# Prompt attention on one Trainium2 core: the scaling of the selected branch's probabilities moves from VectorE to ScalarE

## The chip, the cores and the metric

The kernel runs on one core of a Trainium2 chip (trn2). The metric is the time of one execution on the device, in microseconds (us). Five engines work side by side, each through its own list of instructions in order: TensorE (PE; its weight loads are listed as PEld), VectorE (DVE), ScalarE (ACT), GpSimd (POOL) and SyncE (SP, which issues DMAs here). They wait for each other by semaphores.

## The reference

One layer of a hybrid decoder step: a projection, an mLSTM mixer, an NSA attention mixer with three branches, a merge, and a SwiGLU network; for a prompt of 1024 tokens and for 8 samples of 4 tokens. The change touches the attention of the prompt. For a block of 128 query rows it is, cut to what matters:

```python
s_s = jnp.einsum('btgid,bgtnpd->btginp', qg, kg).astype(f32) * scale - sl[..., None] * dist_s[:, :, :, None]
p_s = masked_softmax(s_s.reshape(B, T, G, I, n_sel * SLC_BLOCK), mask_s).reshape(B, T, G, I, n_sel, SLC_BLOCK)
o_s = jnp.einsum('btginp,bgtnpd->btgid', p_s.astype(vg.dtype), vg)
...
o = gg[..., 0:1] * o_c + gg[..., 1:2] * o_s + gg[..., 2:3] * o_w
```

`o_c` is the compressed branch, `o_s` the selected one, `o_w` the sliding window. A prompt of 1024 tokens has 16 blocks of 64 keys and 16 are selected, so the selected branch sees every key up to the query. 8 heads in 2 groups of 4 share keys and values within a group.

## The kernel before

The program is five stages, one after the other; the change lies in the third, `stage_nsa_prompt`. It works on 16 **batches**: two groups of heads times eight blocks of 128 query rows, `qt` going 0 to 7 in the first group and 7 to 0 in the second. I number the batches 0 to 15, so batches 6 to 9 are the widest. A batch has `(qt + 1) * 128` selected keys (128 to 1024), up to 640 window keys and 63 compressed ones, for each of its 4 heads (`u`, four to a batch).

Scores and probabilities of a head lie in a buffer `scores` with 128 query rows and all three branches side by side. What is done with them, and where:

- TensorE makes scores (`scores_slc`, L1847 and L1849; `scores_win_cmp`, L1862 to L1865).
- VectorE adds the distance bias and takes the row maximum (`biased_slc` L1987, `biased_win_cmp` L1998 and L2000).
- ScalarE takes the exponent and the row sums (`exp_slc` L1920, `exp_win_cmp` L1928).
- For two heads at a time VectorE makes `row_factor`, the branch gate divided by the row sum (`factors`, L2015 and L2016), **and scales the selected probabilities of these two heads by it (L2027)**. GpSimd scales the window and compressed ones (L1799, L1804).
- The scaled probabilities are cut into **tiles** of 128 keys. For each tile TensorE transposes four heads into PSUM (`turn`, L1879, three banks in rotation), ScalarE copies the result rounded to `probsT_h` (`high_part`, L1939), VectorE makes the remainder `probsT_l` (`low_part`, L2033), and TensorE multiplies both with the values (`pv`, L1894 and L1896).

Two batches overlap: while the tiles of batch b go through, the scores of batch b + 1 are made. Each engine's order is written out by the same rules. `steps_at(b, n)` spreads eight steps (s = 0 to 7; even: selected scores of a head, odd: its window and compressed ones) over the first three quarters of the batch's tiles n. VectorE calls `factors` for the first two heads of batch b + 1 right after step 5, and for the last two at tile `factors_at(b)`, four tiles before the batch's end or later. The order within a tile differs between the engines: VectorE does the tile's steps first and its `low_part` after them, then, at `factors_at`, the factors; ScalarE does `high_part` first and the steps after it.

The first transposition of a batch waits until all four heads have their selected probabilities scaled:

```python
if n == 0:
    pe.wait_ge(s_slc, HG * (b + 1))
```

and transposition x waits for the low part x - 3, which frees its bank.

Of the kernel before, what the change touches and what calls it, by code (L numbers as in the profile page):

```python
# [23 lines left out]
P = 128  # L24
# [1655 lines left out]
def stage_nsa_prompt(k):  # L1680
# [67 lines left out]
    def factors_at(b):  # L1748

        count = first_tile[b + 1] - first_tile[b]  # L1750
        return max((2 * HG - 1) * count * 3 // (8 * HG) + 1, count - 4)
# [23 lines left out]
    with nc.Block() as block:  # L1775
# [137 lines left out]
        @block.scalar  # L1913
        def _(act):
            def exp_slc(u):
                b, i = u // HG, u % HG
                keys = (batches[b][1] + 1) * P
                s = s_buf[u % NS]
                act.wait_ge(s_ta, u + 1)
                act.activation(s[:, 0:keys], s[:, 0:keys], ACT.Exp, bias=top[:, u % NS, 0:1], scale=-1.0,  # L1920
                               accum_out=sums[b % 2][:, i:i + 1]).then_inc(s_ea, 1)

            def exp_win_cmp(u):
                b, i = u // HG, u % HG
                s = s_buf[u % NS]
                act.wait_ge(s_tb, u + 1)
                for br, (a, m) in ((WINB, (SEQ, min(batches[b][1] + 1, WT) * P)), (CMP, (SEQ + LW, NCB))):
                    ins = act.activation(s[:, a:a + m], s[:, a:a + m], ACT.Exp, bias=top[:, u % NS, br:br + 1], scale=-1.0,  # L1928
                                         accum_out=sums[b % 2][:, br * HG + i:br * HG + i + 1])
                ins.then_inc(s_eb, 1)  # L1930

            def high_part(x):
                b, n, (_, _, _, m) = tiles[x]
                act.wait_ge(s_turn, x + 1)
                if x == 4:
                    act.wait_ge(s_vl, 3 * NG)
                if x >= NPT:
                    act.wait_ge(s_pv, x - NPT + 1)
                act.copy(pt_h[x % NPT][0:m, :], ps[0:m, 4 + x % NTB, :]).then_inc(s_ph, 1)  # L1939

            def out_part(b):
                g, _ = batches[b]
                act.wait_ge(s_pv, first_tile[b + 1])
                if b:
                    act.wait_ge(s_out, b)
                act.copy(part[own_rows(g), :], ps[other_rows(g), 7, :]).then_inc(s_part, 1)

            def value_high(n):
                src, h, _ = value_parts(VALUES[n])
                act.copy(h, src).then_inc(s_vh, 1)  # L1950

            value_high(0)
            for u in range(HG):
                exp_slc(u)
                exp_win_cmp(u)
                if u:
                    value_high(u)
            value_high(4)
            value_high(5)
            for x, (b, n, _) in enumerate(tiles):  # L1960
                high_part(x)
                if b and n == LAG - 1:
                    out_part(b - 1)
                for s in steps_at(b, n):
                    u = (b + 1) * HG + s // 2
                    (exp_win_cmp if s % 2 else exp_slc)(u)
            out_part(NBAT - 1)

        @block.vector
        def _(dve):  # L1970
            link = Chain(dve, s_chain)

            def room(u):
                b = u // HG
                if b >= 2:
                    dve.wait_ge(s_turn, first_tile[b - 1])

            def biased_slc(u):

                b, h = u // HG, batches[u // HG][0] * HG + u % HG  # L1980
                keys = (batches[b][1] + 1) * P
                room(u)
                if u == HG:
                    dve.wait_ge(k.states_stored, 48)
                dve.wait_ge(s_a, u + 1)
                two = ps[:, 0:2, :].rearrange("p a n -> p (a n)")
                dve.tensor_tensor_reduce(s_buf[u % NS][:, 0:keys], two[:, 0:keys], k.dist[:, SEQ - keys:SEQ], -SLOPES[h],  # L1987
                                         -3 * NEG, ALU.add, ALU.min, top[:, u % NS, 0:1]).then_inc(s_ta, 1)

            def biased_win_cmp(u):  # L1990

                b, h = u // HG, batches[u // HG][0] * HG + u % HG
                qt = batches[b][1]
                win = min(qt + 1, WT) * P
                s = s_buf[u % NS]
                dve.wait_ge(s_b, u + 1)
                two = ps[:, 2:4, :].rearrange("p a n -> p (a n)")
                dve.tensor_tensor_reduce(s[:, SEQ:SEQ + win], two[:, 0:win], k.dist[:, SEQ + LW - win:SEQ + LW], -SLOPES[h],  # L1998
                                         -3 * NEG, ALU.add, ALU.min, top[:, u % NS, 1:2])
                dve.tensor_tensor_reduce(s[:, SEQ + LW:SEQ + LW + NCB], ps[:, 3, P:P + NCB],  # L2000
                                         k.dist[:, SEQ + LW + 56 - 8 * qt:][:, 0:NCB], -SLOPES[h], -3 * NEG, ALU.add, ALU.min,
                                         top[:, u % NS, 2:3]).then_inc(s_tb, 1)

            def factors(u):

                b, i = u // HG, u % HG
                g, qt = batches[b]
                f = factor[b % 2][:].rearrange("p (b i) -> p i b", i=HG)[:, i - 1:i + 1, :]
                total = sums[b % 2][:].rearrange("p (b i) -> p i b", i=HG)[:, i - 1:i + 1, :]
                dve.wait_ge(s_ea, u + 1)  # L2010
                dve.wait_ge(s_eb, u + 1)
                if u >= 2 * HG:
                    dve.wait_ge(s_win, u + 1 - 2 * HG)
                    dve.wait_ge(s_cmp, u + 1 - 2 * HG)
                link(dve.reciprocal(f, total))  # L2015
                ins = dve.tensor_tensor(f, f, k.gates[:, qt, g * HG + i - 1:g * HG + i + 1, :], ALU.mult)  # L2016
                if qt == 0:

                    link(ins)
                    ins = dve.tensor_scalar(f[:, :, CMP:], f[:, :, CMP:], k.has_cmp[:], None, ALU.mult)  # L2020
                ins.then_inc(s_fac, 1)
                dve.wait_ge(s_fac, u // 2 + 1)
                keys = (qt + 1) * P
                for v in (u - 1, u):
                    c = v % HG
                    s = s_buf[v % NS]
                    dve.tensor_scalar(s[:, 0:keys], s[:, 0:keys], factor[b % 2][:, c:c + 1], None, ALU.mult)\  # L2027
                       .then_inc(s_slc, 1)

            def low_part(x):  # L2030
                b, n, (_, _, _, m) = tiles[x]
                dve.wait_ge(s_ph, x + 1)
                dve.tensor_tensor(pt_l[x % NPT][0:m, :], ps[0:m, 4 + x % NTB, :], pt_h[x % NPT][0:m, :].bitcast(F32),  # L2033
                                  ALU.subtract).then_inc(s_pl, 1)

            def out_sum(b):
                g, qt = batches[b]
                own = own_rows(g)
                dve.wait_ge(s_part, b + 1)
                dve.tensor_tensor(k.bT[own, :, qt * P:(qt + 1) * P], ps[own, 7, :].rearrange("p (i q) -> p i q", i=HG),  # L2040
                                  part[own, :].rearrange("p (i q) -> p i q", i=HG), ALU.add).then_inc(s_out, 1)

            def value_low(n):
                src, h, l = value_parts(VALUES[n])
                dve.wait_ge(s_vh, n + 1)
                dve.tensor_tensor(l, src, h.bitcast(F32), ALU.subtract).then_inc(s_vl, 1)

            for u in range(HG):
                biased_slc(u)
                biased_win_cmp(u)  # L2050
            factors(1)
            factors(3)
            for n in range(NG + 1):
                value_low(n)
            for x, (b, n, _) in enumerate(tiles):
                if 1 <= x <= NG + 1:
                    value_low(NG + x)
                for s in steps_at(b, n):
                    u = (b + 1) * HG + s // 2
                    (biased_win_cmp if s % 2 else biased_slc)(u)  # L2060
                    if s == 5:
                        factors(u - 1)
                low_part(x)
                if b and n == LAG - 1:
                    out_sum(b - 1)
                if n == factors_at(b) and b + 1 < NBAT:
                    factors((b + 2) * HG - 1)
            k.sample.fill_rows(k, dve, link)
            out_sum(NBAT - 1)
# [1770 lines left out]
```

## Time and profile before

| | |
|---|---|
| time, median of 3 runs (lowest to highest) | 2082.37 us (2080.25 to 2087.34) |
| the profiled execution's own time | 2075.24 us |
| its span, first to last instruction | 2073.2 us |
| TensorE, VectorE, ScalarE, GpSimd busy in the span | 93%, 61%, 41%, 20% |
| the prompt's attention in that span | 493 to 797 us |

Busy time is the sum of an engine's instructions, and a wait is the idle time before an instruction together with what released it. Matmuls overlap in TensorE's pipeline, so its busy share is no measure of its speed. The chain that ended last, as the profile's page gives it, covers the matmuls of the last stage only, and tells nothing of the attention stage; that one is read from its waits and its order in time.

### The profile page before, as it was taken

The numbers are of one execution on the slowest core, as the hardware profiler recorded it, in microseconds if no ns is written. First come the engines' busy times: TensorE is split into PE (matmuls) and PEld (weight loads), VectorE is DVE, ScalarE is ACT, GpSimd is POOL, SyncE is SP. The second block draws the span as 40 slices with busy tenths as digits, with TensorE's granted clock in tenths as the row PEclk, the third lists the DMA queues.
The fourth block names the chain that finished last, engine by engine and source line by source line (L and its number), as shares of the span: only waits on it lengthen the run. The fifth ranks groups of instructions, "written<-read, shape, count | busy, mean of one in ns | idle before, by whom it ended". The sixth has DMA issues, their size and how long they took to land. (4 is left out here: it accounts for less than half of the span.)

```text
span 2073.2 us, 34367 instructions
## 1 busy us (share of the span) xinstructions
PE 1935.5 (93%) x13738; PEld 1794.0 (87%) x13738; DVE 1254.3 (61%) x2239; ACT 842.8 (41%) x1693; POOL 418.5 (20%) x413
## 2 busy tenths in 40 slices
PE   6999999986898888999899999999999999999997
PEld 6999999975676664565799999999999999999997
DVE  6988864266898883504243346876666666554734
ACT  4333323355676673312232245533333333344533
POOL 2445322112655564322100002100000000000000
PEclk9999999995899998999999999999999999999999
DMA  6465541101001014444533323322222222752234
GB/s 216 121 193 169 159 148 48 42 6 41 1 1 41 1 32 167 143 153 159 172 92 96 82 79 117 104 83 73 86 75 87 78 79 83 239 176 82 84 111 139
DMA packets 212781, 210.47 MB, mean 102 GB/s; under 512 B 22902, under 2 KB 180828, under 8 KB 207311
## 3 DMA queue, kind: packets, MB, share of 16 engines
q1 hardware_dynamic: 200119, 158.22, 25.3%
q0 software_dynamic: 7104, 39.46, 5.6%
q10 hardware_dynamic: 5400, 10.61, 1.6%
q8 instruction: 109, 1.79, 0.4%
q14 instruction: 49, 0.40, 0.1%
HBM read 173.98 MB, written 38.43 MB: 102 GB/s over the span
## 5 line engine op out<-in xcount | busy, mean ns | idle before, releaser
L3601 PE MATMUL banks<-mixed_parts,ffn_w_h 128*128 128x264 f32 x2464 | 400.7, 284 | 0.0
L3601 PEld LDWEIGHTS banks<-mixed_parts,ffn_w_h 128*128 128x128 f32 x2464 | 341.7, 188 | 0.0
L3601 PE MATMUL banks<-mixed_parts,ffn_w_l 128*128 128x264 f32 x1232 | 252.7, 284 | 0.7 <-DVE x1T L3378 0.7
L3617 PE MATMUL banks<-mixed_parts,ffn_w_h 128*128 128x264 f32 x1232 | 200.5, 285 | 0.0
L3601 PEld LDWEIGHTS banks<-mixed_parts,ffn_w_l 128*128 128x128 f32 x1232 | 192.6, 188 | 0.9 <-issue 0.9
L3617 PEld LDWEIGHTS banks<-mixed_parts,ffn_w_h 128*128 128x128 f32 x1232 | 171.2, 189 | 0.0
L89 PE MATMUL banks<-fm_hT_h,fm_w_l 128*128 128x352 f32 x648 | 146.8, 335 | 1.4 <-DVE hT_l L918 1.4
L89 PE MATMUL banks<-hT_l,fm_w_h 128*128 128x352 f32 x648 | 140.0, 324 | 0.0
L89 PE MATMUL banks<-fm_hT_h,fm_w_h 128*128 128x352 f32 x648 | 139.8, 324 | 0.0
L680 POOL TENSOR_TENSOR fm_w_l<-fm_raw,fm_w_h 128x512 fp32r<-128x512 f32 x54 | 94.7, 1755 | 216.5 <-ACT fm_w_h L754 216.3
L1879 PE MATMUL banks<-ident,scores 128*128 128x128 f32 (+1 forms) x592 | 96.8, 289 | 35.6 <-DVE probsT_l L2033 22.4
L3617 PE MATMUL banks<-mixed_parts,ffn_w_l 128*128 128x264 f32 x616 | 126.5, 287 | 1.9 <-DVE mixed_parts L3321 1.9
L1799 POOL TENSOR_SCALAR scores<-scores,row_factor 128x640 f32<-128x640 f32 (+4 forms) x64 | 105.0, 1649 | 107.3 <-DVE row_factor L2016 99.9
L2033 DVE TENSOR_TENSOR probsT_l<-banks,probsT_h 128x512 fp32r<-128x512 f32 (+1 forms) x148 | 100.1, 684 | 38.9 <-ACT probsT_h L1939 37.7
L1879 PEld LDWEIGHTS banks<-ident,scores 128*128 128x128 f32 (+1 forms) x592 | 68.0, 145 | 57.1 <-DVE scores L2027 21.6
L89 PEld LDWEIGHTS banks<-hT_l,fm_w_h 128*128 128x128 f32 x648 | 111.0, 189 | 0.0
L89 PEld LDWEIGHTS banks<-fm_hT_h,fm_w_h 128*128 128x128 f32 x648 | 110.5, 189 | 0.0
L89 PEld LDWEIGHTS banks<-fm_hT_h,fm_w_l 128*128 128x128 f32 x648 | 106.7, 190 | 2.6 <-DVE hT_l L918 1.5
L3312 DVE TENSOR_TENSOR ffn_w_l<-ffn_down_raw,ffn_w_h 128x512 fp32r<-128x512 f32 (+1 forms) x110 | 69.2, 634 | 58.9 <-ACT ffn_w_h L3095 58.7
L1939 ACT CAST probsT_h<-banks 128x512 fp32r<-128x512 f32 (+1 forms) x148 | 82.3, 575 | 54.3 <-PE banks L1879 54.1
L3617 PEld LDWEIGHTS banks<-mixed_parts,ffn_w_l 128*128 128x128 f32 x616 | 96.2, 190 | 2.2 <-issue 2.1
L3095 ACT CAST ffn_w_h<-ffn_w_sums 128x512 fp32r<-128x512 f32 x88 | 54.7, 621 | 102.0 <-PE banks L3601 100.9
(541 smaller groups left out, 4329.7 us busy)
## 6 DMA issues: line engine op xcount, KB each, us to landing
ffn_raw<-in_w_ffn_in_dram SPq DMA_DIRECT2D x44, 512.0 KB, 5.0
act_copy<-ffn_act_rows SPq DMA_DIRECT2D x44, 264.0 KB, 2.2
mixed<-act_copy SPq DMA_DIRECT2D x44, 264.0 KB, 5.8
fm_raw<-in_w_in_dram SPq DMA_DIRECT2D x44, 256.0 KB, 3.0
ffn_down_raw<-in_w_ffn_out_dram SPq DMA_DIRECT2D x10, 1024.0 KB, 5.0
early_w_raw<-in_w_in_dram SPq DMA_DIRECT2D x32, 256.0 KB, 2.9
merge_raw<-in_w_in_dram SPq DMA_DIRECT2D x32, 256.0 KB, 2.9
merge_raw<-in_w_o_dram SPq DMA_DIRECT2D x32, 256.0 KB, 3.0
```

The costliest lines, as they stand in the source:

```text
L89: mm = pe.matmul(out[:, bank, 0:cols.stop - cols.start], w[:, kt, :], x[:, kd, cols], start=(first and n == 0), stop=(last and n == 2))
L680: pool.tensor_tensor(w_l[n % NSPLIT][:], raw[n % NRAW][:], w_h[n % NSPLIT][:].bitcast(F32), ALU.subtract)\
L1799: pool.tensor_scalar(s, s, factor[b % 2][:, WINB * HG + i:WINB * HG + i + 1], None, ALU.mult)\
L1879: mm = pe.transpose(ps[0:m, 4 + x % NTB, i * P:(i + 1) * P], s_buf[(b * HG + i) % NS][:, col:col + m], k.ident[:])
L1939: act.copy(pt_h[x % NPT][0:m, :], ps[0:m, 4 + x % NTB, :]).then_inc(s_ph, 1)
L2033: dve.tensor_tensor(pt_l[x % NPT][0:m, :], ps[0:m, 4 + x % NTB, :], pt_h[x % NPT][0:m, :].bitcast(F32), ALU.subtract).then_inc(s_pl, 1)
L3095: act.copy(m.part(m.f_h[g % NSLOT], g), m.weights(g)).then_inc(m.s_fh, 1)
L3312: dve.tensor_tensor(m.part(m.f_l[g % NSLOT], g), m.weights(g), m.part(m.f_h[g % NSLOT], g).bitcast(F32), ALU.subtract).then_inc(m.s_fl, 1)
L3601: mm = pe.matmul(ps[:, bank + h, 0:HC], w[:, kt, :], m.mix_r[m.cell(h, kt)][:, m.MIX[name], part, :], start=(fresh and kt == 0 and j == 0) ...
L3617: mm = pe.matmul(ps[:, 2 * j + c, 0:HC], w[g % NSLOT][:, j, :], x[:, c, :], start=(kt == 0 and n3 == 0), stop=(kt == FT - 1 and n3 == 2))
```

## The change

The two L2027 instructions leave `factors` on VectorE. ScalarE gets a function `scale_slc` that does the same multiplication, as a `Copy` activation with the factor as its scale, for two heads at a time. It stands at two places in a batch: after step 6 for the first two heads, and at tile `factors_at(b)` after that tile's high part for the last two. VectorE, before it overwrites a factor, now also waits for the scaling that read the old one.

```diff
+            def scale_slc(u):
+                b = u // HG
+                keys = (batches[b][1] + 1) * P
+                act.wait_ge(s_fac, u // 2 + 1)
+                for v in (u - 1, u):
+                    s, i = s_buf[v % NS], v % HG
+                    act.activation(s[:, 0:keys], s[:, 0:keys], ACT.Copy, scale=factor[b % 2][:, i:i + 1]).then_inc(s_slc, 1)
...
             value_high(4)
             value_high(5)
+            scale_slc(1)
+            scale_slc(3)
             for x, (b, n, _) in enumerate(tiles):
                 high_part(x)
...
                     (exp_win_cmp if s % 2 else exp_slc)(u)
+                    if s == 6:
+                        scale_slc(u - 2)
+                if n == factors_at(b) and b + 1 < NBAT:
+                    scale_slc((b + 2) * HG - 1)
...
                 if u >= 2 * HG:
+                    dve.wait_ge(s_slc, u + 1 - 2 * HG)
                     dve.wait_ge(s_win, u + 1 - 2 * HG)
...
                 ins.then_inc(s_fac, 1)
-                dve.wait_ge(s_fac, u // 2 + 1)
-                keys = (qt + 1) * P
-                for v in (u - 1, u):
-                    c = v % HG
-                    s = s_buf[v % NS]
-                    dve.tensor_scalar(s[:, 0:keys], s[:, 0:keys], factor[b % 2][:, c:c + 1], None, ALU.mult)\
-                       .then_inc(s_slc, 1)
```

On ScalarE, in batch 6 (whose steps make the scores of batch 7, with 1024 selected keys), the difference is this; `scores4` to `scores7` are the four heads' buffers, `probsT_h` the high parts:

```order
 L1920 ACTIVATE scores7_5224,row_sum1_5244<-scores7_5224,row_neg_max_5242 128x1024
+L1947 ACTIVATE scores4_5221<-scores4_5221,row_factor1_5246 128x1024
+L1947 ACTIVATE scores5_5222<-scores5_5222,row_factor1_5246 128x1024
 L1939 CAST probsT_h1_5231<-banks 128x512
 L1928 ACTIVATE scores7_5224,row_sum1_5244<-scores7_5224,row_neg_max_5242 128x640
 L1928 ACTIVATE scores7_5224,row_sum1_5244<-scores7_5224,row_neg_max_5242 128x63
 L1939 CAST probsT_h2_5232<-banks 128x512
+L1947 ACTIVATE scores6_5223<-scores6_5223,row_factor1_5246 128x1024
+L1947 ACTIVATE scores7_5224<-scores7_5224,row_factor1_5246 128x1024
 L1939 CAST probsT_h3_5233<-banks 128x512
 L1939 CAST probsT_h4_5234<-banks 128x512
```

The first new pair stands between the exponent of step 6 and the high part of tile 8, the second between the high parts of tiles 9 and 10.

On VectorE at the second of these places (tile 9 of batch 6), `probsT_l` being the low parts, the program before has:

```order
L2033 TENSOR_TENSOR probsT_l2_5238<-banks,probsT_h2_5232 128x512
L2015 RECIPROCAL row_factor1_5246<-row_sum1_5244 128x2x3
L2016 TENSOR_TENSOR row_factor1_5246<-row_factor1_5246,branch_gates_64 128x2x3
L2027 TENSOR_SCALAR scores6_5223<-scores6_5223,row_factor1_5246 128x1024
L2027 TENSOR_SCALAR scores7_5224<-scores7_5224,row_factor1_5246 128x1024
L2033 TENSOR_TENSOR probsT_l3_5239<-banks,probsT_h3_5233 128x512
```

The changed program has the same rows there without the two scalings, at other line numbers:

```order
L2041 TENSOR_TENSOR probsT_l2_5238<-banks,probsT_h2_5232 128x512
L2030 RECIPROCAL row_factor1_5246<-row_sum1_5244 128x2x3
L2031 TENSOR_TENSOR row_factor1_5246<-row_factor1_5246,branch_gates_64 128x2x3
L2041 TENSOR_TENSOR probsT_l3_5239<-banks,probsT_h3_5233 128x512
L2041 TENSOR_TENSOR probsT_l4_5240<-banks,probsT_h4_5234 128x512
L2041 TENSOR_TENSOR probsT_l5_5241<-banks,probsT_h5_5235 63x512
```

So VectorE goes from the factors straight to the low part of tile 10, whose high part now stands behind the second pair on ScalarE.

## Rows read from the trace of the kernel before

**Rows 1.** Windows view of the attention stage: length, busy time by engine, TensorE clock

```profile
core 0: us, PE busy (x) PEld busy (x) DVE busy (x) ACT busy (x) POOL busy (x), PEclk, DMA share, GB/s
493.00:797.00 304.00, 247.82 (x1400) 197.42 (x1400) 254.78 (x703) 208.71 (x555) 179.76 (x194) 0.94 0.06 18
```

**Rows 2.** Waits view, 493 to 797 us: us in total, times, longest

```profile
ACT probsT_h L1939 <- PE banks L1879: 54.1, 32, 4.7
DVE probsT_l L2033 <- ACT probsT_h L1939: 37.7, 49, 1.8
...
ACT scores L1920 <- DVE row_neg_max L1987: 27.6, 25, 2.4
...
PEld banks L1879 <- DVE scores L2027: 21.6, 13, 3.1
...
PE banks L1879 <- DVE scores L2027: 13.0, 7, 2.6
```

**Rows 3.** Groups of instructions by line: busy us, mean ns, idle before

```profile
L2027 DVE TENSOR_SCALAR scores<-scores,row_factor 128x128 f32<-128x128 f32 (+7 forms) x64 | 43.1, 718 | 1.1
L1920 ACT ACTIVATE scores<-scores,row_neg_max 128x128 f32<-128x128 f32 (+7 forms) x64 | 49.6, 775 | 27.8 <-DVE row_neg_max L1987 27.6
```

**Rows 4.** The same by form, widest and narrowest, and another `Copy` with a scale

```profile
L2027 DVE TENSOR_SCALAR scores<-scores,row_factor 128x1024 f32<-128x1024 f32 x8 | 7.8, 1021 | 0.1
L1920 ACT ACTIVATE scores<-scores,row_neg_max 128x1024 f32<-128x1024 f32 x8 | 9.2, 1152 | 7.9 <-DVE row_neg_max L1987 7.9
L1920 ACT ACTIVATE scores<-scores,row_neg_max 128x128 f32<-128x128 f32 x8 | 3.1, 394 | 0.0
L745 ACT ACTIVATE x_all<-x_all,rstd_x 128x1024 f32<-128x1024 f32 x3 | 3.2, 1135 | 0.0
```

**Rows 5.** Timeline, VectorE, batch 6, both places: start, length, instruction, x count, [idle before]

```profile
622.93 0.17 DVE L2016 TENSOR_TENSOR row_factor<-row_factor,branch_gates 128x6 f32<-128x6 f32 x1
623.14 1.96 DVE L2027 TENSOR_SCALAR scores<-scores,row_factor 128x1024 f32<-128x1024 f32 x2
625.02 0.68 DVE L2033 TENSOR_TENSOR probsT_l<-banks,probsT_h 128x512 fp32r<-128x512 f32 x1
...
631.06 0.17 DVE L2016 TENSOR_TENSOR row_factor<-row_factor,branch_gates 128x6 f32<-128x6 f32 x1
...
633.15 1.87 DVE L2033 TENSOR_TENSOR probsT_l<-banks,probsT_h 128x512 fp32r<-128x512 f32 x3
634.95 1.20 DVE L1987 CUSTOM_DVE_ANT_0 scores<-banks,distances 128x1024 f32<-128x1024 f32 x1
```

**Rows 6.** Timeline of ScalarE over the same two places

```profile
626.87 1.15 ACT L1920 ACTIVATE scores<-scores,row_neg_max 128x1024 f32<-128x1024 f32 x1 [2.32 <-DVE row_neg_max L1987]
...
628.02 0.56 ACT L1939 CAST probsT_h<-banks 128x512 fp32r<-128x512 f32 x1
...
629.64 1.53 ACT L1939 CAST probsT_h<-banks 128x512 fp32r<-128x512 f32 x3
...
634.64 0.59 ACT L1939 CAST probsT_h<-banks 128x512 fp32r<-128x512 f32 x1 [2.33 <-PE banks L1879]
```

**Rows 7.** VectorE at the second place in batches 10 and 13 (640 and 256 keys)

```profile
725.95 0.17 DVE L2016 TENSOR_TENSOR row_factor<-row_factor,branch_gates 128x6 f32<-128x6 f32 x1
...
727.63 0.68 DVE L2033 TENSOR_TENSOR probsT_l<-banks,probsT_h 128x512 fp32r<-128x512 f32 x1
...
774.65 0.17 DVE L2016 TENSOR_TENSOR row_factor<-row_factor,branch_gates 128x6 f32<-128x6 f32 x1
...
775.61 0.68 DVE L2033 TENSOR_TENSOR probsT_l<-banks,probsT_h 63x512 fp32r<-63x512 f32 x1
```

**Rows 8.** ScalarE at the first place in batch 12 (384 keys)

```profile
757.79 0.62 ACT L1920 ACTIVATE scores<-scores,row_neg_max 128x384 f32<-128x384 f32 x1 [0.61 <-DVE row_neg_max L1987]
```

**Rows 9.** Windows view at the end of batch 2: a slow stretch, and the next

```profile
532.90:536.30 3.40, 3.40 (x13) 2.92 (x12) 2.77 (x11) 2.28 (x7) 3.21 (x7) 0.50 0.00 0
536.30:549.90 13.60, 10.42 (x61) 8.13 (x59) 10.84 (x30) 9.41 (x26) 7.43 (x6) 1.00 0.01 2
```

## The prediction

> **What bounds the kernel now.** The change stays inside the prompt's attention, so I read that stage first as a whole: 304 us, in which VectorE is busy 254.8 us, TensorE 247.8, ScalarE 208.7 and GpSimd 179.8 [rows 1]. No engine is full, so the order of the waits decides. In the waits of that stage the reader is to see a ring: ScalarE waits for TensorE's transpositions (54.1 us), VectorE for ScalarE's high parts (37.7 us), and TensorE for VectorE: 21.6 and 13.0 us of that until the selected probabilities are scaled by L2027, the instructions that move [rows 2]. ScalarE also waits 27.6 us until VectorE has biased scores [rows 2]. Two of these waits are VectorE's scalings passed on, so I then read batch 6 in order of time, at the two places where pairs of scalings stand.
>
> First place (after step 5). The factors are done at 623.10, the pair takes 1.96 us, and the low part comes at 625.02, 1.92 us behind the factors [rows 5]. Behind it stand that tile's low part and the bias of step 6, and ScalarE sits idle for it: 2.32 us before the exponent at 626.87 [rows 6]. Second place (tile 9). Factors at 631.23, pair, next low part at 633.15, again 1.92 us behind [rows 5]. ScalarE had made the high parts of tiles 10 and 11 long before (the three from 629.64 on), so VectorE does three low parts without a gap and goes on to the next batch's first bias at 634.95 [rows 5, 6]. ScalarE waits 2.33 us, until the next batch's first transposition [rows 6]. From the factors on, VectorE alone sets the pace across the batch boundary.
>
> **What moves, and its price.** VectorE loses 64 scalings, 43.1 us [rows 3]. ScalarE gains 64. I price them by its exponents on the same buffers and widths, 64 for 49.6 us [rows 3]; at 1024 keys one takes 1152 ns, and another `Copy` with a column as scale takes 1135 ns for as many elements [rows 4]. The accumulator read that follows an exponent isn't needed here. ScalarE's instructions start before the one ahead has ended: three high parts take 1.53 us [rows 6], some 0.48 from start to start with 0.57 each, so I take 0.1 us off for the overlap. A pair then takes 2.10 us at 1024 keys, 1.03 at 384 and 0.82 at 256 (on the line between 1152 and 394 ns [rows 4]). VectorE's pairs held up the next instruction for 1.92 us at 1024, 1.51 at 640 and 0.79 at 256 [rows 5, 7]. The pair costs almost the same on either engine. Busy times would become VectorE 212 and ScalarE 258: the loads change places. What decides is what stands in front of and behind the pair.
>
> The Trainium skill, "Perfetto Trace Analysis", section "Optimizing Scalar/DVE Operations", says that work which either engine can do may well go to ScalarE when VectorE is saturated. VectorE is busy for 84% of the stage [rows 1], so the rule would make the move and expect a gain; that gain is the rival "faster" below, and the rows as I read them give a loss instead.
>
> *Second place.* VectorE's factors need the low part of tile 9, which needs the high part of tile 9. ScalarE now has the pair in front of high part 10, in order, and can't run ahead as it did. So it waits for the factors, scales, then makes high part 10, and only then can VectorE make low part 10. From the end of the factors: 0.05 us to pass a semaphore (an estimate: VectorE's own scaling starts 0.04 us behind the factors it waits for [rows 5]), the pair, 0.57 for the high part, 0.05 back. At 1024 keys 0.05 + 2.10 + 0.57 + 0.05 = 2.77 us where it was 1.92: +0.85. At 640 (a pair of 1.46) 2.13 against 1.51: +0.62 [rows 7]. At 256, 1.49 against 0.79: +0.70 [rows 7]. Behind low part 10 nothing has slack: the other low parts and the next batch's first bias follow on VectorE without a gap, and what ScalarE does next waits for that bias. The mean of the three is 0.72 us. In 12 of the 15 batches that prepare another (2 to 13) a tile follows the factors. In batches 0, 1 and 14 the factors stand at the last tile, no high part lies between, and the price is the difference of the pairs alone, about nothing. 12 x 0.72 = 8.7 us.
>
> *First place.* VectorE loses 1.92 us in front of the low part and the bias of step 6, so in batch 6 the low part can start at 623.15, and the exponent the same 1.85 us behind it as before, at 625.0 instead of 626.87 [rows 5, 6]. Then ScalarE spends 2.10 us on its own pair before the high part that stood at 628.02 [rows 6]: 625.0 + 1.15 (to the next start) + 2.10 = 628.25, +0.23. The freed time on VectorE is taken back by the wait for that high part. In narrower batches the idle time in front of the exponent was shorter than the pair: 0.61 us against 1.03 at 384 keys [rows 8], so +0.4; elsewhere it is about 0. I take +0.15 for each of 15: 2.3 us. Bounds: -0.1 (at 640 keys VectorE's 1.51 goes and ScalarE's 1.46 comes) to +0.4.
>
> *The rest.* VectorE's added wait for a scaling two batches back is long met, since that batch's transpositions lie in between: nothing. The two pairs at the start stand where ScalarE has nothing to do until the first transposition: nothing. GpSimd starts its scaling behind the same factors as before, several tiles ahead of the first transposition that needs it: nothing, and if it were late, it would be late by what the factors are, which is in the sum.
>
> Sum: 8.7 + 2.3 = **+11 us**. The profiled execution took 2075.2 us itself, 2.0 more than its span; it would take 2086. That execution lies 7.1 us under the median of the runs, 2082.4, so I forecast **2093 us** for the median.
>
> **The rivals.**
> *No change.* The boundary's 0.72 us is covered, because TensorE has something else to wait for there, or ScalarE's 2.33 us of idle time [rows 6] take the pair in; only the first place's 2 us stay: 2084 us. For it speaks that this idle time is longer than the pair. Against it: that idle time begins after the high parts which the pair now stands in front of, and the first low part behind the factors is on VectorE's unbroken row.
> *Faster.* VectorE is what the ring waits for, and the pairs vanish in ScalarE's 54.1 + 27.6 us of waits [rows 2]. Then VectorE's delay at the first place goes for nothing in return: 15 times 1.4 us (the mean of 1.92, 1.51 and 0.79) is 21, less the boundary's 8.7: -12, 2070 us. It decides itself at one point: ScalarE has to reach the high part behind the first pair no later than VectorE wants it. Against it: of the 2.32 us of idle time [rows 6] in front of the exponent 1.92 are VectorE's own pair, and go with it.
> *Slower by more.* TensorE's granted clock falls. After the wait at the end of batch 2 it stood at 0.5 (1.2 GHz) for 3.4 us, in which TensorE was busy throughout, 3.40 of 3.40; at 1.0 (2.4 GHz) right behind it was busy 10.42 of 13.60 [rows 9]. So such a stretch does 1.7 us of full-speed work instead of 2.6 and costs 0.9 us. If each of the 12 boundaries, now with a longer wait, brings one: +11 on top, 2104 us. Against it: the mean clock of the stage is 0.94 [rows 1].
>
> **How the numbers follow.** My forecast gets 0.65, no change 0.18, faster 0.10, the fallen clock 0.07. The forecast's own range is 2086 to 2099 (boundary 0.5 to 0.9 us in 12 batches, first place -0.1 to +0.35 in 15, rounded, with the runs' own scatter). The range for 8 in 10 reaches from 2081, below no change, to 2104. A measurement of this kernel can tell about 0.3% from nothing, 6 us. Of the forecast about 0.09 falls below that and counts as the same; slower 0.56 + 0.07 + a bit of no change's scatter = 0.64; same 0.25; faster 0.11.
>
> **What would show it.** In the trace after: at every second place ScalarE waits about 1 us for the factors, then a pair, and VectorE's idle time in front of the low part behind the factors grows from nothing to 2.7 us at 1024 keys. ScalarE's wait in front of step 6's exponent shrinks from 2.3 to about 0.4 us, and VectorE waits longer for high parts: 37.7 us [rows 2] becomes 60 or more. Batches 6 to 9 take about a microsecond more each. I'm wrong if those waits appear and the batches don't grow (then something else set the boundary), if a scaling on ScalarE takes clearly less or more than 1.14 us at 1024 keys, or if TensorE's clock changes in the stage.

## The result, and the profile after

The changed kernel takes 2092.72 us, median of 12 runs (2088.3 to 2105.01), against 2081.68 us for the kernel before (12 runs, 2077.88 to 2087.34): ratio 1.0056 [1.004, 1.0071]. It is 11.0 us slower. The forecast was 2093. The profiled execution has a span of 2089.5 us and takes 2091.26 itself. One of the 12 runs of a kernel below, the one with the second pair two high parts later, took 3122.28 us at a mean granted clock of 0.55 and is not in its ratio.

The windows view of the attention stage of the changed kernel, from 13.4 us ahead of its first high part, as in [rows 1], to 3.7 us behind the end of its last (4.2 in [rows 1]):

```profile
core 0: us, PE busy (x) PEld busy (x) DVE busy (x) ACT busy (x) POOL busy (x), PEclk, DMA share, GB/s
499.70:815.00 315.30, 255.98 (x1399) 209.09 (x1400) 214.30 (x637) 250.46 (x618) 170.28 (x194) 0.89 0.06 18
```

VectorE and ScalarE have changed places, 214 and 250 us where it was 255 and 209 [rows 1], and the stage is 11.3 us longer. Counted more sharply, from the start of its first high part to the end of its last, attention grew from 286.40 to 298.16 us, by 11.8, close to the 11.0 us of the medians. The two profiled spans lie 16.3 us apart, more than that: the first high part comes 6.7 us later (at 506.4 and 513.1 us). That much varies between executions; the kernel before with nothing but matmuls added behind that point, further down, has it at 513.3. TensorE's mean granted clock has fallen from 0.94 to 0.89. The waits of the stage, 490 to 815 us (us in total, times, longest):

```profile
DVE probsT_l L2041 <- ACT probsT_h L1939: 88.0, 72, 3.3
...
PE banks L1879 <- DVE probsT_l L2041: 24.6, 21, 2.7
ACT probsT_h L1939 <- PE banks L1879: 22.2, 24, 2.9
...
PEld banks L1879 <- ACT scores L1947: 17.2, 7, 3.9
...
PE banks L1879 <- ACT scores L1947: 15.5, 7, 3.8
ACT scores L1947 <- DVE row_factor L2031: 14.9, 14, 1.1
ACT scores L1920 <- DVE row_neg_max L2001: 12.7, 18, 1.4
```

The ring of [rows 2] runs the other way round now. VectorE waits 88.0 us for high parts, where it was 37.7; ScalarE waits 22.2 us for transpositions, where it was 54.1. TensorE waits for scaled probabilities at 7 boundaries between batches, 17.2 us ahead of the weight loads, where it was 21.6 us at 13 [rows 2]. (The PE row shows the same waits again ahead of the matmuls, so the two rows don't add up.) At the other six it now waits for low parts: in batch 6 the first transposition of the next batch, which needs the bank that low part 10 frees, starts at 645.55, when that low part, begun at 644.72, is through. Batch 6 in order of time, ScalarE first, both places:

```profile
635.55 1.15 ACT L1920 ACTIVATE scores<-scores,row_neg_max 128x1024 f32<-128x1024 f32 x1 [0.32 <-DVE row_neg_max L2001]
...
636.70 2.17 ACT L1947 ACTIVATE scores<-scores,row_factor 128x1024 f32<-128x1024 f32 x2
638.78 0.56 ACT L1939 CAST probsT_h<-banks 128x512 fp32r<-128x512 f32 x1
...
642.03 2.19 ACT L1947 ACTIVATE scores<-scores,row_factor 128x1024 f32<-128x1024 f32 x2 [1.06 <-DVE row_factor L2031]
644.12 1.52 ACT L1939 CAST probsT_h<-banks 128x512 fp32r<-128x512 f32 x3
```

and VectorE at the second place, up to the next batch's first bias:

```profile
641.82 0.17 DVE L2031 TENSOR_TENSOR row_factor<-row_factor,branch_gates 128x6 f32<-128x6 f32 x1
644.72 1.88 DVE L2041 TENSOR_TENSOR probsT_l<-banks,probsT_h 128x512 fp32r<-128x512 f32 x3 [2.73 <-ACT probsT_h L1939]
646.52 1.21 DVE L2001 CUSTOM_DVE_ANT_0 scores<-banks,distances 128x1024 f32<-128x1024 f32 x1
```

At the second place the factors end at 641.99 and the next low part comes at 644.72, 2.73 us later, where it was 1.92 [rows 5]. All of it is idle time that ends with a high part, and the high part stood behind the pair. From the factors to the next batch's first bias it is 4.53 us now and was 3.72 [rows 5]. At the first place the exponent waits 0.32 us instead of 2.32 [rows 6], and the pair has filled the time that came free.

### The profile page after: what moved, and what is told of

The parts are those of the page before. It is cut to its first block and busy times, and to the rows that moved or that the text cites. A ratio compares the mean times of both kernels' runs of the same rounds, so it can differ in the third digit from the quotient of the medians.

```text
span 2089.5 us, 34367 instructions
## 1 busy us (share of the span) xinstructions
PE 1945.8 (93%) x13738; PEld 1806.5 (86%) x13738; DVE 1213.0 (58%) x2175; ACT 884.7 (42%) x1757; POOL 414.0 (20%) x413
## 5 line engine op out<-in xcount | busy, mean ns | idle before, releaser
L1799 POOL TENSOR_SCALAR scores<-scores,row_factor 128x640 f32<-128x640 f32 (+4 forms) x64 | 95.4, 1501 | 128.7 <-DVE row_factor L2031 121.2
L198 DVE TENSOR_TENSOR cmp_pos_product<-cmp_strides,cmp_pos_weights 128x2048 f32<-128x2048 f32 x34 | 87.7, 2622 | 23.5 <-DMA cmp_strides<-in_cache_k_cmp_dram,page_idx 15.0
```

The source lines that it names most:

```text
L198: dve.tensor_tensor(self.prod_both[:, half, :].rearrange("p (j g d) -> p j g d", j=STRIDE, g=NG), self.x[u % 2][:].rearrange("p (j g d) -> ...
L1799: pool.tensor_scalar(s, s, factor[b % 2][:, WINB * HG + i:WINB * HG + i + 1], None, ALU.mult)\
```

## The experiments

None of these kernels leaves anything out; some add work whose result is unused or unchanged. "Attention" is the length defined above, in the one profiled execution; its differences are to the kernel before. Ratios are to the kernel before on the same chip.

### Which of the two places costs

Two kernels put one pair back on VectorE. A table says which heads VectorE scales, and these count on a semaphore of their own, for which TensorE also waits:

```diff
+    ON_VECTOR = {3: [2, 3]}
...
+                if i not in ON_VECTOR:
+                    return
+                dve.wait_ge(s_fac, u // 2 + 1)
+                keys = (qt + 1) * P
+                for v in ON_VECTOR[i]:
+                    v += b * HG
+                    s = s_buf[v % NS]
+                    dve.tensor_scalar(s[:, 0:keys], s[:, 0:keys], factor[b % 2][:, v % HG:v % HG + 1], None, ALU.mult)\
+                       .then_inc(s_slc_v, 1)
```

With the second pair back on VectorE:

> Only the pair at the second place goes back to VectorE; the first pair stays on ScalarE. Theory (the high part behind the pair on ScalarE, 0.57 to 0.81 us in each of 12 batches): the 8 us of the second place are gone, some 2084 us where before has 2082 and the change 2093, ratio to before 1.000 to 1.002; VectorE's low part follows the factors after 1.92 us again at 1024 keys. Rival (ScalarE's load at the first place, or TensorE's clock): the time stays at 2088 to 2093, ratio 1.003 or more.

Measured: 2083.65 us against 2082.87, 1.001 [0.9995, 1.0024], attention +1.9 us. VectorE at the second place of batch 6 in this kernel:

```profile
637.30 0.17 DVE L2039 TENSOR_TENSOR row_factor<-row_factor,branch_gates 128x6 f32<-128x6 f32 x1
637.50 1.96 DVE L2052 TENSOR_SCALAR scores<-scores,row_factor 128x1024 f32<-128x1024 f32 x2
639.38 1.87 DVE L2058 TENSOR_TENSOR probsT_l<-banks,probsT_h 128x512 fp32r<-128x512 f32 x3
641.18 1.21 DVE L2009 CUSTOM_DVE_ANT_0 scores<-banks,distances 128x1024 f32<-128x1024 f32 x1
```

Factors to bias 3.71 us, as before. With the first pair back on VectorE instead, `ON_VECTOR = {1: [0, 1]}`:

> Only the pair at the first place goes back to VectorE; the second pair stays on ScalarE. Theory: the second place costs its 8 us by itself, 2089 to 2091 us, ratio to before 1.003 to 1.005. Rival (the first place makes the loss): 2084 or less, ratio 1.001 or less.

Measured: 2094.14 us, 1.0061 [1.0047, 1.0075], attention +12.2, a little more than expected. The pair at the second place alone costs as much as the whole change; the pair at the first place alone costs nothing that can be measured in the time. Of its 1.9 us of attention 1.7 lie in batches 0 and 1.

### The engine, or its order

Here all scalings stay on ScalarE, and the second pair stands behind two more high parts, those that ScalarE made ahead in [rows 6] (behind one in batches 2 and 13, where no more tiles follow; unmoved in batches 0, 1 and 14):

```diff
-                if n == factors_at(b) and b + 1 < NBAT:
+                last = first_tile[b + 1] - first_tile[b] - 1
+                if n == min(factors_at(b) + 2, last) and b + 1 < NBAT:
                     scale_slc((b + 2) * HG - 1)
```

> All scaling stays on ScalarE, but the second pair stands two tiles later in its order, behind the high parts that don't wait for anything. Theory: VectorE goes from the factors straight to the low parts, and the first low part of the next batch comes some 0.35 us earlier than before the change instead of 0.85 later: 12 times -0.35 is -4, with +2 from the first place 2080 us, ratio to before 0.997 to 1.000. Rival (ScalarE is simply too full, 250 us of the stage, wherever the pair stands): 2088 or more, ratio 1.003 or more.

Measured: 2076.31 us against 2082.87, 0.9972 [0.9956, 0.9989], attention -2.6. The same 64 instructions are on the same engine, 24 of them one or two high parts later, and the loss is gone. VectorE in batch 6:

```profile
636.79 0.17 DVE L2032 TENSOR_TENSOR row_factor<-row_factor,branch_gates 128x6 f32<-128x6 f32 x1
636.88 1.28 DVE L2042 TENSOR_TENSOR probsT_l<-banks,probsT_h 128x512 fp32r<-128x512 f32 x2
639.69 0.68 DVE L2042 TENSOR_TENSOR probsT_l<-banks,probsT_h 63x512 fp32r<-63x512 f32 x1 [1.53 <-ACT probsT_h L1939]
640.30 1.21 DVE L2002 CUSTOM_DVE_ANT_0 scores<-banks,distances 128x1024 f32<-128x1024 f32 x1
```

Two low parts now follow the factors at once, and only the third waits for the pair: 1.53 us of idle time instead of 2.73, and 3.34 us from factors to bias. Next, that later place together with the second pair split, head 2 on VectorE and head 3 on ScalarE (`ON_VECTOR = {3: [2]}`):

> First pair on ScalarE; of the second pair one head on VectorE behind the factors and one on ScalarE, two tiles later in its order. Theory: behind the factors VectorE needs 0.75 us instead of 1.92 and ScalarE scales beside it, so each of 12 boundaries gains about 1 us on before: -12, with +2 from the first place 2072 us, ratio to before 0.994 to 0.997. Rival (ScalarE too full, or the boundary is set by TensorE): 2080 or more, ratio 0.999 or more.

Measured: 2070.57 us, 0.9948 [0.9932, 0.9963], attention -9.0. VectorE and ScalarE at that place:

```profile
630.69 0.17 DVE L2040 TENSOR_TENSOR row_factor<-row_factor,branch_gates 128x6 f32<-128x6 f32 x1
630.90 0.75 DVE L2053 TENSOR_SCALAR scores<-scores,row_factor 128x1024 f32<-128x1024 f32 x1
...
633.36 1.20 DVE L2010 CUSTOM_DVE_ANT_0 scores<-banks,distances 128x1024 f32<-128x1024 f32 x1
...
630.90 1.15 ACT L1955 ACTIVATE scores<-scores,row_factor 128x1024 f32<-128x1024 f32 x1
```

Both engines scale a head at 630.90, and factors to bias takes 2.50 us. With both pairs split (`ON_VECTOR = {1: [0], 3: [2]}`):

> Both pairs split, one head on VectorE and one on ScalarE at either place, the second place's ScalarE half two tiles later in its order. Theory: the first place, 2 us dearer than before with a whole pair on ScalarE, becomes about as cheap as before or 0.1 us cheaper per batch (0.79 + 1.85 + 1.15 + 1.05 = 4.84 us from factors to high part at 1024 keys, before 4.92): 3 to 4 us under the version that splits the second pair alone, 2067 us, ratio to before 0.992 to 0.994. Rival (the first place has slack and doesn't count): the same 0.995 as that version.

Measured: 2065.19 us against 2084.06, 0.9914 [0.989, 0.9937], a little lower than expected, attention -13.8; the fastest of all, 18.9 us under the kernel before.

### Is ScalarE on the path at both places

An extra `Copy` by 1.0 of one head, in place, ahead of the first pair (`u % HG == 1`) or of the second (`u % HG == 3`) of the changed kernel:

```diff
+                if u % HG == 1:
+                    s = s_buf[u % NS]
+                    act.activation(s[:, 0:keys], s[:, 0:keys], ACT.Copy, scale=1.0).then_inc(s_extra, 1)
+                    act.wait_ge(s_extra, b + 1)
```

> The changed kernel with one copy in place (factor 1.0) of a head's selected probabilities more on ScalarE in front of the first pair, some 0.72 us on the mean and 0.1 for its wait, in each of 15 batches. If ScalarE is on the path there: up to +12 us on the change, 2102 to 2105, ratio to before 1.010 to 1.012. If the first place has slack: +3 or less, ratio 1.0055 to 1.007.

Measured: 2104.44 us against 2084.06, 1.0105 [1.0081, 1.013]; attention is 12.1 us longer than in the changed kernel, 0.8 us for each of 15 batches. TensorE's clock stood at its lower level for 67.9 us of attention, against 54.1 in the changed kernel, so some of this can be the clock's.

> The same extra copy in front of the second pair. Theory: nothing hides it at any of the 12 boundaries with a high part behind the pair, nor at the others, whose first transposition waits for the pair: 0.8 us times 12 to 15, +10 to +12 us on the change, 2103 to 2105, ratio to before 1.010 to 1.012. Rival (the boundary is set by something else): +4 or less, ratio under 1.008.

Measured: 2111.38 us, 1.0129 [1.0104, 1.0153], a little above what was expected; attention is 21.1 us longer than in the changed kernel. TensorE's clock stood at its lower level for 90.6 us of attention, against 54.1 in the changed kernel and 23.1 in the one before, so this price is not that of the copy alone. ScalarE's instructions at both places are on the path.

### The clock at the batch boundaries

The mean clock of the stage had fallen, which my forecast had only as a rival. It falls most in the last batches: 17.1 of the 54.1 us at the lower level lie in batches 13 and 14, where the kernel before has none. Windows of the changed kernel around the end of batch 13, with the columns as above:

```profile
783.00:789.90 6.90, 6.08 (x42) 5.03 (x40) 4.71 (x17) 6.24 (x20) 1.84 (x2) 1.00 0.00 1
789.90:793.07 3.17, 0.14 (x2) 0.06 (x2) 1.69 (x9) 1.38 (x3) 2.38 (x4) 0.90 0.00 0
793.07:804.00 10.93, 10.93 (x45) 9.56 (x45) 5.61 (x29) 6.74 (x27) 9.47 (x21) 0.50 0.00 0
804.00:811.30 7.30, 5.37 (x24) 3.28 (x22) 3.27 (x8) 4.10 (x11) 2.90 (x6) 0.86 0.01 3
```

TensorE is busy for 0.14 of 3.17 us, then works without a gap, 10.93 of 10.93 us, at 0.5 (1.2 GHz). What it waits for is the next bias on VectorE. The wait in the kernel before, and the same one in the changed kernel:

```profile
776.64 0.30 PE L1847 MATMUL banks<-keys_hl,queries_hh 128*128 128x128 f32 x1 [2.37 <-DVE row_neg_max L1987]
793.07 0.45 PE L1847 MATMUL banks<-keys_hl,queries_hh 128*128 128x128 f32 x1 [3.03 <-DVE row_neg_max L2001]
```

It is 0.66 us longer; behind the shorter one the clock stayed at its upper level. On VectorE the low part behind the factors, ahead of that bias, is late by the high part that stands behind the pair:

```profile
790.42 0.17 DVE L2031 TENSOR_TENSOR row_factor<-row_factor,branch_gates 128x6 f32<-128x6 f32 x1
792.04 0.68 DVE L2041 TENSOR_TENSOR probsT_l<-banks,probsT_h 63x512 fp32r<-63x512 f32 x1 [1.45 <-ACT probsT_h L1939]
792.64 0.27 DVE L2001 CUSTOM_DVE_ANT_0 scores<-banks,distances 128x128 f32<-128x128 f32 x1
```

The Trainium skill, "TensorE: Matmul & The Clock Gate", section "Loop structure matters more than you think", says that the loop nest decides whether matmuls keep the high clock, with a wait for a transfer as the bad example; here the wait is for VectorE's bias and the DMA share is 0.00, and the clock falls all the same. To test it, TensorE gets ten unused 128x128 matmuls ahead of each batch's first scores, from batch 2 on, into the bank that these overwrite:

```diff
+                if b > 1 and i == 0:
+                    for _ in range(10):
+                        pe.matmul(ps[:, 0, 0:P], k.ident[:], k.ident[:], start=True, stop=True)
```

> The changed kernel with ten matmuls more on TensorE (identity times identity into a bank that the next scores overwrite) at the start of each batch boundary from batch 2 on, where TensorE otherwise waits for the scaling. Question: how much of the loss is TensorE's granted clock, which in the profile of the change stood at 0.5 for 17 us of batches 13 and 14, against none before. If the clock makes 3 to 4 us there: the slow stretches of the last batches go, and the time is 2088 to 2090, ratio to before 1.002 to 1.004. If only the order on ScalarE counts: 2092 to 2094, ratio 1.005 to 1.006.

Measured: 2086.71 us against 2084.06, 1.0021 [1.0004, 1.0037], mean clock of the execution 0.974 instead of 0.964; the lower level holds for 20.3 us of attention instead of 54.1. As a control, the same matmuls in the kernel before:

> The kernel before with the same ten matmuls more on TensorE at each boundary: the control to the changed kernel with them (ratio 1.002). If they only lift slow stretches that the change brought, the kernel before, with no slow stretch in batches 4 to 14, stays at 0.999 to 1.001, and the change's own order costs 0.2%. If they help any version by 3 to 4 us, it comes to 0.998, and the order costs about 0.4%.

Measured: 2082.81 us against 2081.26, 1.0008 [0.9995, 1.0021], so they are no gain in themselves. In the kernel with both pairs split:

> The version with both pairs split (ratio 0.991) with the same ten matmuls. If slow stretches of the clock still cost it something, 2061 to 2064 us, ratio 0.989 to 0.991; if the matmuls only take TensorE's time there, 2066 or more, 0.992 or more.

Measured: 2075.9 us, 0.9981 [0.9966, 0.9995], where the split alone had 0.9914 in an earlier set of runs. VectorE now waits for scores behind the added matmuls; first the split alone, then with them:

```profile
DVE scores L2010 <- PE banks L1853: 2.3, 5, 0.7
DVE scores L2013 <- PE banks L1856: 12.2, 13, 1.7
```

The lower clock holds for 16.8 us of attention instead of 37.1, and attention is 10.7 us longer all the same. So the matmuls don't help where the waits they would fill are short. Last, side by side, the matmuls ahead of the first scores of batches 13 to 15 alone (`b > 12`; they are made at the ends of batches 11 to 13), and the change again:

> The changed kernel with the ten matmuls at the last three boundaries alone (into batches 12, 13 and 14), where the profile of the change has its long slow stretches. If the clock's share of the loss lies there, the time is 3 to 4 us under the change itself on the same chip, and batches 13 and 14 lose their slow stretches. If the gain of the matmuls at all boundaries came from elsewhere, within 1 us of the change.

> The changed kernel once more, on the same chip as the run beside it, as its direct comparison: 2091 to 2094 us, ratio to before 1.004 to 1.007.

Measured: 2090.05 us with them, 1.0038 [1.0023, 1.0054], and 2093.12 without, 1.0069 [1.0043, 1.0096]: 3.1 us apart, as the clock would have it, but the intervals overlap, so the times alone don't settle it. The windows of the kernel with the matmuls at the end of batch 13, the two that answer to 789.90:793.07 and 793.07:804.00 above:

```profile
792.70:795.50 2.80, 2.80 (x27) 2.78 (x25) 1.00 (x4) 1.67 (x4) 1.39 (x2) 1.00 0.00 0
795.50:806.40 10.90, 7.54 (x51) 5.89 (x49) 7.68 (x35) 8.17 (x32) 9.64 (x22) 0.96 0.01 2
```

TensorE is busy through the wait, and does more matmuls behind it (51 against 45) in 7.54 us instead of 10.93. From batch 11 on, where the first added matmuls stand, this attention is 2.6 us shorter than that of the change run beside it (65.8 against 68.4). The whole of attention is only 0.7 shorter: batch 3, which this edit doesn't touch, took 2.2 us more in this execution, with 7.9 us at the lower clock instead of 3.0.

## Why the prediction was right

The total was right, 11.0 us against 11, and so was the mechanism at the second place. But the order's two terms, forecast at 11.0, came to some 8.5 of the 11.8 us that attention grew by, and some 3.3 us, put down to the clock below, were missing; that these nearly cancel is luck.

**The second place: right.** Its mechanism was that high part 10 stands behind the pair on ScalarE, and 8.7 us was its price. Measured from the end of the factors to the next low part, in all batches 2 to 13, it grew by 8.0 us: from 1.92 to 2.73 in batch 6 (+0.81 for the forecast 0.85), by 0.57 in batch 10 (for 0.62) and by 0.66 in batch 13 (for 0.70). "Nothing has slack" behind low part 10 was too strong: the delays of batches 2 to 12 add up to 7.3 us, and these batches grew by 6.2. One pair back on VectorE takes the delay away; two high parts ahead of the pair turn it into a small gain. Both came out as forecast.

**The first place: about right as a sum, in the wrong batches.** "+0.15 for each of 15: 2.3 us" was mis-sized for each batch. In batches 2 to 13 the time from the first factors to the second grew by 0.2 us in all (between -0.35 and +0.37 in single ones). In batch 6 the first high part behind the exponent comes 5.00 us after the factors end, where it was 4.92, and the forecast had said +0.23. The trade of VectorE's pair for ScalarE's is even there. It isn't because ScalarE had room: with the extra copy attention grows by 0.8 us a batch.

**Batches 0 and 1: too small.** They were costed at nothing at the second place, with 0.15 each in the first place's term, and grew by 1.6 us together. That comes with the first pair: with it alone on ScalarE they grow by 1.7 us, with the second alone by 0.1. So nearly all of the first place's 2.3 us arose in two batches; why there is open.

**The clock: missed.** It was a rival with 0.07, as 12 boundaries of 0.9 us each. It came, but at the last batches: batches 13 and 14 grew by 2.7 and 2.6 us, and 0.7 of that is the second place's price. Over batches 13 to 15 attention grew by 4.0, some 3.3 of it not explained by the order, and the matmuls at the last boundaries took back 2.6 there in the trace and 3.1 in the median. So the parts are: 1.6 for batches 0 and 1, 6.2 for 2 to 12, 4.0 for the rest, 11.8 in one profiled pair; the second profiled execution of the changed kernel gives 1.7, 6.2 and 4.0. By the forecast's own list ("if TensorE's clock changes in the stage") this was a way to be wrong.

**What would show it.** ScalarE's wait for the factors (1.06 us for about 1), VectorE's idle time (2.73 for 2.7), the exponent's wait (0.32 for about 0.4) and VectorE's waits for high parts (88.0 for 60 or more) came as forecast. So did a scaling at 1024 keys, the mean of eight:

```profile
L1947 ACT ACTIVATE scores<-scores,row_factor 128x1024 f32<-128x1024 f32 x8 | 8.7, 1138 | 2.1 <-DVE row_factor L2031 2.1
```

1138 ns against 1.14 us. All 64 took 45.8 us, not 49.6, mostly because the two of a pair overlap (their single times add up to 48.9); one by one they are 6 to 14 ns cheaper than exponents of the same width. The batches were less regular than "about a microsecond more each": 6 to 9 grew by 0.9, 0.9, 0.4 and 0.5.

**The rule for a gain.** The Trainium skill, "Perfetto Trace Analysis", section "Optimizing Scalar/DVE Operations", says that offloading to ScalarE may pay when VectorE is saturated. VectorE's 84% of the stage did not make it pay: 43.1 us of scalings fewer on VectorE gave 11.0 us more. The same section says that where ScalarE and VectorE aren't saturated but keep other engines waiting, breaking up instructions may let work finish sooner. No run here shows that: the split pairs (0.9914) place whole scalings on either engine.

**The clock elsewhere.** In batches 4, 6, 7 and 9 the changed kernel also has 3.4 us each at the lower level, where the kernel before has none. They cost nothing that can be seen: the kernel with the second pair alone on ScalarE has none either, and these batches take as long. Batches 4 to 11 of the kernel before, of that kernel and of the changed one:

```profile
568.84:747.57 178.73, 154.19 (x907) 121.16 (x906) 158.20 (x365) 126.41 (x301) 102.35 (x92) 1.00 0.05 16
569.30:753.84 184.54, 154.73 (x908) 120.88 (x906) 145.27 (x349) 140.16 (x317) 98.06 (x92) 1.00 0.05 16
576.80:761.09 184.29, 156.64 (x908) 126.16 (x906) 132.02 (x333) 153.69 (x333) 95.12 (x92) 0.96 0.05 15
```

So here, with the clock at 1.00 throughout, the order alone costs 5.8 us, and the changed kernel's 5.6 are no more.

**Open.** The matmuls at every boundary (1.0021) and at the last ones only (1.0038) differ, with intervals that overlap and in two sets of runs. With the matmuls in both kernels, attention is 6.7 us longer after the change (294.13 against 287.46), but the medians lie 3.9 us apart (2086.71 and 2082.81, in two sets of runs). How the loss divides between order and clock is known to a few us only.

## What to carry to other kernels

Work that costs the same on two engines is placed by what stands behind it in order, not by which engine is busier: look at the first instruction behind the new place, and at who waits for it. Before dropping a move that lost, shift it behind whatever the engine could already have done, and try to split it, so that both engines work from the moment the input is there. When a wait at a boundary grows, read the granted clock of the work behind it as well.

## What the runs showed of the hardware

VectorE's and GpSimd's scalings slow each other. Both start behind the same factors. On VectorE the widest form took 1021 ns on average [rows 4], in pairs of 1.96 us [rows 5]; in each of the four pairs the first takes 753 or 754 ns and the second 1287 to 1291. The one scaling of the split pair took 0.75 us, in the rows above. In the kernel before, GpSimd's commonest form, and then the same in the changed kernel:

```profile
L1799 POOL TENSOR_SCALAR scores<-scores,row_factor 128x640 f32<-128x640 f32 x32 | 67.4, 2114 | 68.0 <-DVE row_factor L2016 68.0
```

```profile
L1799 POOL TENSOR_SCALAR scores<-scores,row_factor 128x640 f32<-128x640 f32 x32 | 60.1, 1889 | 81.0 <-DVE row_factor L2031 81.0
```

The mean of 2114 ns hides two kinds: the first scaling behind each factors, beside VectorE's pair, takes 2175 to 2694 ns, and the second, when VectorE's pair is done, 1880 to 1889. In the changed kernel, where VectorE scales nothing, all 32 take 1884 to 1896. With the second pair alone back on VectorE, only the 8 scalings beside it take longer, 2242 to 2473. What VectorE's second scaling takes more than its first follows GpSimd's columns: 215, 323, 429 and 535 ns at 256, 384, 512 and 640 keys, and still 533 to 538 at 768 to 1024, where GpSimd's stay at 640. (One of the 16 pairs at 640 keys and more shows no such delay; the GpSimd scaling beside it is the one of 2694 ns.) That the two meet at one resource is argued from the timing. It also says why splitting a pair gains more than moving it: VectorE keeps the scaling that runs at 0.75 us, and the one that is slowed goes elsewhere.
